# A mixer and expert layer: the way from the out projection to the first expert in another order, and the general path taken off the end of the expert stage

## The diff under test

Between the out projection and the first expert: `a2` and `sh2` (scale and shift of the norm) are made earlier. The shift's part of the router logits, before 16 matmuls with the shift broadcast over 128 rows and 2 with the bias, is now a column of 32 numbers (`shift logits`, ahead of the out projection), which VectorE spreads on a diagonal (`Jc`) and one matmul on all rows (`shifts`). The rows of `gate2` for the second bias are taken from `G2R`, which already exists, and `B2` lies on two groups of 32 partitions with 512 columns each. The split of the first bias into a high and a low part (`B1S`) moves into the out projection. `rms` goes ahead of the copy of `parts`, `posm` and `ST` ahead of `HL`. The first gather does all `HH` products, then all `HL` products. The bias and the first two units of expert 0 are multiplied ahead of the counts, the turned places and the gates. At the end of the expert stage VectorE decides on the general path ahead of the last expert's `ob`, which now stands in both branches; TensorE and ScalarE decide where they did. The diff is cut to this (indents are shortened, the general path's own body, which only renames its signal, is left out):

```diff
+def same(self):
+
 return self.sem, 1
...
+Jc = v1(rt + 672, 32, 0, 32)
...
-gT = v1(rt, 256, 0, 32)
+gT = v1(rt, 256)
...
-B2 = v1(o_ws + 1024, 1024, 0, 32)
+B2 = v1(o_ws + 1024, 512)
...
-for hf in range(2):
-    mod_row(hf, 2, hf).then_inc(*P.tick(("gate1", hf)))
-for g in range(2):
-    t = pe.matmul(PS[64 * g:64 * g + 64, 2, :], sel_w(2 + g)[:, 0:64], modr[:, 2, :], start=True, stop=True)
-t.then_inc(*P.tick("gate2"))
 for b, p0 in ((1, 64), (2, 0)):
     for cc in range(4):
         o = 8 * (b - 1) + 2 * cc
         t = pe.matmul(PS[:, 3, o:o + 2], modr[:, b, cc * 128:(cc + 1) * 128],
                       ident[:, p0:p0 + 64:32], start=True, stop=True)
 t.then_inc(*P.tick("mod2 turned"))
+for hf in range(2):
+    mod_row(hf, 2, hf).then_inc(*P.tick(("gate1", hf)))
+for g in range(2):
+    t = pe.matmul(PS[64 * g:64 * g + 64, 2, :], sel_w(2 + g)[:, 0:64], modr[:, 2, :], start=True, stop=True)
+t.then_inc(*P.tick("gate2"))
 pe.wait_ge(*done("Y"))
 for m in range(4):
     turn(lambda i, k: Y[:, i, k * 128:(k + 1) * 128], m, 4 + m, "y turned")
+pe.wait_ge(s_load["rw"], 16)
+pe.wait_ge(s_load["rb"], 16)
+pe.wait_ge(*done("s2"))
+for k in range(8):
+    pe.matmul(PS[0:32, 3, 64:65], rw[:, k, :], sh2[:, k:k + 1], start=k == 0, stop=False)
+pe.matmul(PS[0:32, 3, 64:65], rbrow, CT(C_ONE, 1, 0, 1), start=False, stop=True).then_inc(
+    *P.tick("shift logits"))
 pe.wait_ge(*done(("G1B", 1)))
 pe.wait_ge(*done("G2R"))
-pe.wait_ge(*done("s2"))
 for k in range(8):
     _, hi, lo, _, _ = piece("out", k)
     pe.wait_ge(*done(("out", "lo", k)))
...
         pe.wait_ge(*done(("yL", k // 2)))
     for ns in range(2):
         for i in range(2):
+            if k == 0 and (i, ns) == (1, 1):
+                pe.wait_ge(*done("Jc"))
             t = mm3(pe, PS[:, 2 * i + ns, :], yH[:, k, i * 128:(i + 1) * 128],
                     yL[:, k, i * 128:(i + 1) * 128], hi[:, ns * 512:(ns + 1) * 512],
                     lo[:, ns * 512:(ns + 1) * 512], k == 0, k == 7)
...
-pe.wait_ge(s_load["rw"], 16)
-pe.wait_ge(s_load["rb"], 16)
-for k in range(8):
-    pe.matmul(PS[:, 1, 64:96], sh2[:, k:k + 1].to_broadcast([128, 128]), rw[:, k, :], start=k == 0, stop=False)
-pe.matmul(PS[:, 1, 64:96], CT(C_ONE, 128, 0, 1), rbrow, start=False, stop=True).then_inc(*P.tick("shift logits"))
+pe.matmul(PS[:, 1, 64:96], CT(C_ONE, 128, 0, 32), Jc, start=True, stop=True).then_inc(*P.tick("shifts"))
 for k in range(8):
     pe.wait_ge(*done(("h2T", k)))
     q = 32 * (k % 4)
...
 for i in range(2):
     t = pe.matmul(PS[:, 1, i * 32:(i + 1) * 32], parts[:, i * 128:(i + 1) * 128], J, start=True, stop=True)
 t.then_inc(*P.tick("logits"))
-for hf in range(2):
-    t = pe.matmul(PS[0:32, 6 + hf, :], sel_w(2 + hf)[:, 0:32], modr[:, 2, :], start=True, stop=True)
-t.then_inc(*P.tick("gate2 rows"))
 pe.wait_ge(*done("chosen"))
 pe.matmul(PS[:, 2, 0:32], CT(C_T1), gt[:, 0, :], start=True, stop=True)
 pe.matmul(PS[:, 2, 32:64], ones, gt[:, 0, :], start=True, stop=False)
 pe.matmul(PS[:, 2, 32:64], CT(C_T1), gt[:, 1, :], start=False, stop=True).then_inc(*P.tick("places"))
-pe.matmul(PS[0:1, 3, 0:32], CT(C_ONE, 1), gt[:, 0, :], start=True, stop=False)
-pe.matmul(PS[0:1, 3, 0:32], CT(C_ONE, 1), gt[:, 1, :], start=False, stop=True).then_inc(*P.tick("counted"))
...
 
-pe.wait_ge(*done("B2"))
 pe.wait_ge(*done(("ST", 0)))
-pe.wait_ge(*done(("HL", 1)))
-for kk in range(4):
-    gather(0, kk, 4 + kk)
+pe.wait_ge(*done(("HH", 1)))
+for k in range(8):
+    for i in range(2):
+        pe.matmul(PS[:, 4 + k // 2, (k % 2) * 256:(k % 2) * 256 + 256], HH[:, i, k * 128:(k + 1) * 128],
+                  ST[:, i, :], start=i == 0 and k % 2 == 0, stop=False)
+for k in range(8):
+    for i in range(2):
+        pe.wait_ge(*done(("HL", i)))
+        t = pe.matmul(PS[:, 4 + k // 2, (k % 2) * 256:(k % 2) * 256 + 256], HL[:, i, k * 128:(k + 1) * 128],
+                      ST[:, i, :], start=False, stop=i == 1 and k % 2 == 1)
+    if k % 2:
+        t.then_inc(*P.tick(("gathered", 0, k // 2)))
+pe.wait_ge(*done("SB1 0"))
+pe.wait_ge(*done("B1S"))
+mlp1_bias(0, 0)
+for k8 in (0, 1):
+    pe.wait_ge(*done(("xgt", 0, 0)))
+    pe.wait_ge(*landed(("w1", 0, k8)))
+    mlp1(unit(("w1", 0, k8)), slots_of(0), 0, k8).then_inc(*P.tick(("w1", 0, k8)))
+pe.matmul(PS[0:1, 3, 0:32], CT(C_ONE, 1), gt[:, 0, :], start=True, stop=False)
+pe.matmul(PS[0:1, 3, 0:32], CT(C_ONE, 1), gt[:, 1, :], start=False, stop=True).then_inc(*P.tick("counted"))
 pe.wait_ge(*done("pos"))
 for i in range(2):
     t = pe.transpose(PS[0:32, 2, i * 128:(i + 1) * 128], posm[:, i, :], ident)
 t.then_inc(*P.tick("pos turned"))
-pe.wait_ge(*done("SB1 0"))
-pe.wait_ge(*done("B1S"))
-mlp1_bias(0, 0)
 pe.wait_ge(*done("posT"))
 pe.wait_ge(*done("cnt"))
 places(P, 0, ("placed", 0))
...
 for i in range(2):
     t = pe.transpose(PS[0:32, 2, 256 + i * 128:384 + i * 128], gate[:, i, :], ident)
 t.then_inc(*P.tick("gate turned"))
-for k8 in (0, 1):
-    pe.wait_ge(*done(("xgt", 0, 0)))
-    pe.wait_ge(*landed(("w1", 0, k8)))
-    mlp1(unit(("w1", 0, k8)), slots_of(0), 0, k8).then_inc(*P.tick(("w1", 0, k8)))
 pe.wait_ge(*done("gT"))
 here = pe.value_load(cnt[0:1, 0:1], min_val=0, max_val=256)
 second_gather(0, here > CAP)
...
-                if i:
-                    pe.wait_ge(*done(("acc", -1, 0)))
-                for ns in range(2):
-                    t = pe.matmul(PS[:, HB[h1][ns], :], gT[:, i * 128:(i + 1) * 128],
-                                  B2[:, ns * 512:(ns + 1) * 512], start=True, stop=True)
+                pe.wait_ge(*done(("acc", -1, 0) if i else "B2"))
+                for g in range(2):
+                    t = pe.matmul(PS[:, HB[h1][g], :], gT[64 * g:64 * g + 32, i * 128:(i + 1) * 128],
+                                  B2[64 * g:64 * g + 32, :], start=True, stop=True)
                 t.then_inc(*P.tick(("back", -1, i)))
...
 dve.tensor_scalar(gr, gr, 1.0 / 64, 1e-6, ALU.mult, ALU.add).then_inc(*V.tick("y means"))
+dve.wait_ge(*done("mod2 turned"))
+turned = PS[:, 3, 0:16].rearrange("p (b c q) -> p b q c", b=2, c=4)
+dve.scalar_tensor_tensor(out=a2.rearrange("p (q c) -> p q c", q=2), in0=turned[:, 1, :, :], scalar=1.0,
+                         in1=gcol[:, :, RID["norm2_g"]].rearrange("p (q c) -> p q c", q=2),
+                         op0=ALU.add, op1=ALU.mult).then_inc(*V.tick("a2"))
+dve.tensor_copy(sh2.rearrange("p (q c) -> p q c", q=2), turned[:, 0, :, :]).then_inc(*V.tick("s2"))
 dve.wait_ge(*done("y roots"))
 dve.reciprocal(gr, gr).then_inc(*V.tick())
 dve.wait_ge(*V.now())
...
-dve.wait_ge(*done("mod2 turned"))
-turned = PS[:, 3, 0:16].rearrange("p (b c q) -> p b q c", b=2, c=4)
-dve.scalar_tensor_tensor(out=a2.rearrange("p (q c) -> p q c", q=2), in0=turned[:, 1, :, :], scalar=1.0,
-                         in1=gcol[:, :, RID["norm2_g"]].rearrange("p (q c) -> p q c", q=2),
-                         op0=ALU.add, op1=ALU.mult).then_inc(*V.tick("a2"))
-dve.tensor_copy(sh2.rearrange("p (q c) -> p q c", q=2), turned[:, 0, :, :]).then_inc(*V.tick("s2"))
...
-for n in range(1, 8):
+    if m == 0:
+        dve.wait_ge(*done("shift logits"))
+        dve.tensor_tensor(Jc, ident[0:32, 0:32], PS[0:32, 3, 64:65].to_broadcast([32, 32]), ALU.mult).then_inc(
+            *V.tick("Jc"))
+for n in range(1, 4):
+    lo("out", n)
+for g in range(2):
+    p0 = 32 + 64 * g
+    dve.wait_ge(*done("B1H"))
+    dve.tensor_tensor(B1S[p0:p0 + 32, :], B1raw[p0:p0 + 32, :], B1S[p0:p0 + 32, :].bitcast(F32),
+                      ALU.subtract).then_inc(*V.tick("B1S"))
+for n in range(4, 8):
     lo("out", n)
...
-dve.wait_ge(*done("shift logits"))
+dve.wait_ge(*done("shifts"))
 dve.tensor_copy(cB, PS[:, 1, 64:96]).then_inc(*V.tick("cB"))
+rms("n2", None)
 dve.wait_ge(*done("slot1"))
 dve.wait_ge(*done("parts"))
 dve.tensor_copy(parts, PS[:, 0, 0:256]).then_inc(*V.tick("parts kept"))
-rms("n2", None)
...
 dve.tensor_tensor(gt, gt, eq, ALU.add).then_inc(*V.tick("chosen"))
+dve.wait_ge(*done("places"))
+dve.wait_ge(*done("chosen"))
+dve.tensor_tensor(posm, PS[:, 2, 0:64].rearrange("p (t n) -> p t n", t=2), gt, ALU.mult).then_inc(
+    *V.tick("pos"))
+
+def slots(Q, out, src, name):
+    dve.tensor_tensor(out, CT(C_IOTA, 64).rearrange("p (t q z) -> p t q z", t=1, q=1).to_broadcast(
+        [128, 2, out.shape[2], 64]), src.rearrange("p t (q o) -> p t q o", o=1).to_broadcast(
+        [128, 2, out.shape[2], 64]), ALU.is_equal).then_inc(*Q.tick(name))
+
+def picks(b):
+    slots(V, ST.rearrange("p t (q z) -> p t q z", q=4), posm[:, :, 4 * b:4 * b + 4], ("ST", b))
+
+dve.wait_ge(*done("pos"))
+picks(0)
 for i in range(2):
     dve.wait_ge(*done(("HH", i)))
     dve.scalar_tensor_tensor(out=HL[:, i, :], in0=X[:, i, :], scalar=rr[i], in1=HH[:, i, :].bitcast(F32),
                              op0=ALU.mult, op1=ALU.subtract).then_inc(*V.tick(("HL", i)))
-dve.wait_ge(*done("places"))
-dve.wait_ge(*done("chosen"))
-dve.tensor_tensor(posm, PS[:, 2, 0:64].rearrange("p (t n) -> p t n", t=2), gt, ALU.mult).then_inc(
-    *V.tick("pos"))
-
```

(167 more changed lines are left out.)

## The program it belongs to

```python
y = _rms(y.reshape(b, s, D_MIX // HEAD_DIM, HEAD_DIM)).reshape(b, s, D_MIX) * out_norm_g
x = x + gate1 * (y @ w_out)
h2 = rms_norm(x, norm2_g) * (1 + scale2) + shift2
logits = h2 @ router_w + router_b            # inside moe_ffn, with xt = h2
top_vals, top_idx = lax.top_k(logits, 4)
top_w = softmax(top_vals)
# for each of 32 experts, gate_e being 0 where a token did not choose it:
u = h2 @ w1 + b1                             # w1: 1024 x 2048
glu, lin = min(u[:, ::2], 7), clip(u[:, 1::2], -7, 7)
out = (glu * sigmoid(1.702 * glu) * (lin + 1)) @ w2 + b2   # w2: 1024 x 1024
acc = acc + gate_e[:, None] * out
x = x + gate2 * acc
```

## The kernel as it stood

| | |
|---|---|
| time, median of 3 runs | 1778.58 us (1777.73 to 1786.69) |
| the profiled execution: its own time, and its span | 1785.55 us, 1783.7 us |
| PE, DVE, ACT busy in the span | 1634.8, 678.7, 427.0 us |
| 195 to 227 us (out projection) | PE busy 29.61 us, granted clock 0.95, DMA 288 GB/s |
| 227 to 246 us (routing) | PE busy 15.34 us, granted clock 0.60, DMA 38 GB/s |
| 246 to 264 us (gather, start of expert 0) | PE busy 13.87 us, granted clock 0.76, DMA 10 GB/s |
| 264 to 300 us (experts 0 and 1) | PE busy 35.48 us, granted clock 1.00, DMA 383 GB/s |
| 300 to 400 us (experts) | PE busy 95.86 us, granted clock 0.95, DMA 417 GB/s |
| 400 to 1200 us (experts) | PE busy 741.18 us, granted clock 0.99, DMA 401 GB/s |
| 1242 to 1260 us (after the last expert) | PE busy 6.64 us, granted clock 0.62, DMA 201 GB/s |

### Profiler output for the unedited kernel

The page is one execution under the profiler, slowest core; times in us unless marked ns, Lnnn a source line. Parts: engine busy times, 40 slices in busy tenths (PEclk is TensorE's granted clock), DMA queues, the critical chain, the costliest instruction groups (busy, mean ns, idle before and its releaser), DMA issues. The chain is left out here.

```text
span 1783.7 us, 21589 instructions
## 1 busy us (share of the span) xinstructions
PE 1634.8 (92%) x8566; PEld 914.8 (51%) x8566; DVE 678.7 (38%) x933; ACT 427.0 (24%) x648; POOL 3.7 (0%) x10
## 2 busy tenths in 40 slices
PE   4999989999899998999999889886898999889998
PEld 1786653343233332433333222221866998679986
DVE  2554452232232222222222222221685665356654
ACT  2334421100011010011111010000724444344443
POOL 0000000000000000000000000000000000000000
PEclk9997979989999999899999999999898999989999
DMA  9564919997899999989999999999425555445540
GB/s 360 206 244 156 343 58 395 414 418 317 344 415 417 416 416 416 418 350 389 417 415 418 414 418 414 418 415 386 144 71 157 182 184 188 141 138 181 185 160 24
DMA packets 142336, 533.20 MB, mean 299 GB/s; under 512 B 9954, under 2 KB 60665, under 8 KB 106221
## 3 DMA queue, kind: packets, MB, share of 16 engines
q1 hardware_dynamic: 141900, 530.32, 76.3%
q0 software_dynamic: 288, 0.79, 0.1%
HBM read 530.02 MB, written 1.05 MB: 298 GB/s over the span
## 5 line engine op out<-in xcount | busy, mean ns | idle before, releaser
L760 PE MATMUL ps<-ring,arena 128*64 128x512 f32 x2176 | 525.6, 610 | 19.9 <-DMA ring<-in_w_mlp 16.7
L760 PEld LDWEIGHTS ps<-ring,arena 128*64 128x64 f32 x2176 | 139.0, 138 | 285.4 <-issue 228.8
L778 PE MATMUL ps<-ring,arena 128*64 128x512 f32 x1088 | 248.0, 599 | 22.5 <-DMA ring<-in_w_mlp 19.0
L1202 DVE TENSOR_TENSOR wl<-ring,wh 128x1024 fp32r<-128x1024 f32 x132 | 161.2, 1225 | 138.2 <-ACT wh L1854 138.2
L437 PE MATMUL ps<-hth,wh 128*128 128x256 f32 x704 | 199.3, 283 | 1.7 <-DVE htl L1705 1.7
L439 PE MATMUL ps<-hth,wl 128*128 128x256 f32 x704 | 200.0, 284 | 0.0
L438 PE MATMUL ps<-htl,wh 128*128 128x256 f32 x704 | 198.5, 282 | 0.0
L1551 DVE TENSOR_TENSOR arena<-ps,arena 128x1024 f32<-128x1024 f32 x70 | 85.6, 1225 | 280.2 <-PE ps L785 259.9
L1854 ACT ACTIVATE wh<-ring 128x1024 fp32r<-128x1024 f32 x132 | 139.0, 1058 | 150.2 <-PE ps L439 150.2
L778 PEld LDWEIGHTS ps<-ring,arena 128*64 128x64 f32 x1088 | 75.5, 137 | 188.6 <-issue 139.6
L1571 DVE TENSOR_TENSOR arena<-ps,arena 128x512 f32<-128x512 f32 x34 | 23.5, 692 | 352.7 <-PE ps L778 352.7
(11 more groups left out here) (362 smaller groups left out, 1794.2 us busy)
## 6 DMA issues: line engine op xcount, KB each, us to landing
ring<-in_w_mlp SPq DMA_DIRECT2D x384, 1024.0 KB, 19.4
ring<-in_w_ada SPq DMA_DIRECT2D x24, 1024.0 KB, 6.8
ring<-in_ffn_w_gate SPq DMA_DIRECT2D x22, 1024.0 KB, 5.3
ring<-in_ffn_w_up SPq DMA_DIRECT2D x22, 1024.0 KB, 5.4
ring<-in_ffn_w_down SPq DMA_DIRECT2D x22, 1024.0 KB, 4.9
ring<-in_w_in SPq DMA_DIRECT2D x12, 1024.0 KB, 11.8
ring<-in_w_in_ab SPq DMA_DIRECT2D x6, 1024.0 KB, 12.9
ring<-in_w_out SPq DMA_DIRECT2D x4, 1024.0 KB, 6.8
```

What stands on the lines that cost most here:

```text
L760: t = pe.matmul(PS[64 * g:64 * g + 64, HB[hb][ns], :], x[:, k8, :], u[:, f:f + 512], start=False, stop=k8 == 7)
L778: t = pe.matmul(PS[64 * g:64 * g + 64, 3, :], a4[:, kc, 64 * kg:64 * kg + 64], u[:, c, g * 512:(g + 1) * 512], start=k8 == 0, stop=k8 == 7)
L1202: dve.tensor_tensor(l, src, h.bitcast(F32), ALU.subtract).then_inc(*V.tick((st, "lo", n)))
```

## A guess before measuring

It took the expert stage as bound by transfers, with the first unit's release setting its end. 1778.58 - 6 (first expert) - 3.5 (end) = 1769 us; it predicted 1769.5 us, range 1764 to 1776 us.

## Measured

The edit hardly moved the run time (-0.27%).

| | before | after |
|---|---|---|
| median of 15 runs | 1782.17 us (1777.73 to 1786.99) | 1777.43 us (1775.23 to 1783.30) |
| ratio, with 95% interval | | 0.9973 (0.9960 to 0.9986) |
| the profiled execution's own time, and its span | 1785.55 us, 1783.7 us | 1775.24 us, 1773.4 us |

The change takes 4.8 us off (2.5 to 7.1 by the interval), half of the 9.1 us that were forecast. The median of before itself was 3.6 us higher over 15 runs than over the three that stood ahead of the prediction. The two profiled executions differ by 10.3 us, more than twice the measured difference, so this pair must not be read as the effect: that of before lies near the top of its runs, that of after near the bottom.

What follows compares the result with a forecast made beforehand.

Steps and rivals of the forecast that it cites:

- the moment at which the first unit of the ring comes free: Expert stage, bound by transfers at 417 GB/s: an earlier first unit carries to the stage's end almost one for one.
- 9 to 10 us would come off the road: Before the first expert: shift logits, gate rows, time before and in the gather, and TensorE's wait for `B1S` leave the path.
- the shift logits' 16 products: On the way to the first expert: the shift logits, 3.46 us, come off the path, nearly all of it.
- The 3.46 us of standing for the bias: Before the first expert's bias: TensorE's 3.46 us of standing for `B1S` comes off the path.
- 2 to 3 us would be given back: First expert: counts, turned places and gates follow the first two units with round trips to VectorE, costing about 2 to 3 us.
- the split of the first bias would delay a low part of the out projection: Out projection: `B1S`, 2.47 us, delays a low part by about 1 us.
- the 6 us forecast at the first expert: First expert: about 6 us left of the 9 to 10 us after what is given back.
- The 3.5 us forecast at the end: Last addition: VectorE's 6.40 us stand goes under `w2`; half the gain hidden by TensorE's and ScalarE's jumps, 3.5 us counted.
- The base: Whole kernel: the time before the change, 1778.58 us, from which the forecast's gains were subtracted.

Runs made afterwards that it cites:

- the new routing alone: Kernel before with new shift logits, gate rows from `G2R`, and VectorE's new order up to `HL`; bias, gather, units, end as before: 1780.70 against 1781.14 us, 0.9999.

## Afterwards

### Why the prediction was right or wrong

The main cause of the measured outcome is the road from the out projection to the first expert. With that part of the change alone the kernel took 1775.41 us against 1780.90 us (ratio 0.9966, 0.9950 to 0.9982); with only VectorE's decision on the general path moved (the end) it took 1780.33 us (ratio 0.9997, 0.9987 to 1.0007). The whole change has 0.9973. The direction was right and the size twice too large: 9.1 us forecast, 4.8 us measured.

- **That the moment at which the first unit of the ring comes free would carry through to the expert stage's end almost one for one: right in the main.** The road took 66.5 to 75.7 us in eleven traces, and the expert stage behind it 943.8 to 946.1 us in ten of them; the eleventh had 947.7 us behind a road of 70.4 us. SyncE's longest wait goes with the road: 36.8, 34.1 and 33.1 us in three traces with the road of before, 32.1 us in the kernel after, and 28.4 us in the kernel with the whole road and the first units multiplied late.
- **That 9 to 10 us would come off the road: too large.** Measured from the first product of the out projection to expert 0, the code of before takes 72.8, 74.1 and 75.7 us in three traces. With the whole road, and the first units where they were, it is 66.5 us. That is 7.6 us off the middle one, or 8.7 us without the 1.1 us that the moved bias costs in the out projection, and 1.7 us of it are shorter products of the second bias behind the first units, for which the forecast had no term. The terms were read from the one trace in which TensorE's clock was granted at 0.56 of full speed over 228 to 250 us: the shift logits' 16 products cost 3.46 us there and 1.87 us in the two others. The 3.46 us of standing for the bias is not of that kind. It was the same in every trace of a kernel that had it, and in the times it is the largest single step: the new routing alone was level with before (1780.70 against 1781.14 us, ratio 0.9999); with the bias moved too it was 1771.76 against 1780.62 us (ratio 0.9945, 0.9920 to 0.9970).
- **That 2 to 3 us would be given back, since counts, turned places and gates now stand behind the first two units: right in kind, too small.** With only that order undone, the road took 66.45 us where the four traces with it took 69.9 to 70.4 us, so it costs 3.6 us. The kernel was at 1771.58 us against 1781.14 us (ratio 0.9932, 0.9911 to 0.9953). A unit's place in the ring comes free only when both passes have ticked, so to multiply it earlier frees nothing. The old order hid TensorE's two decisions under four units in one piece (7.1 to 9.8 us over the traces); the new one puts a hole of 5.9 us between the second and the third unit, of which 1.1 us are a wait for the copied gates and 2.0 us the decisions; the small products fill the rest.
- **That the split of the first bias would delay a low part of the out projection by about 1 us: right**, 1.1 us.
- **So the 6 us forecast at the first expert were 4.1 us**, 74.1 to 70.0 us.
- **The 3.5 us forecast at the end: the step that failed.** VectorE had stood 6.40 us at its jump over the skipped general path, and the forecast halved that for the jumps of the other engines, by a guess. The last addition did start 5.5 us sooner after its engine was free (idle time 6.40 to 0.93 us), but the second block hardly did. TensorE jumps behind its last product, 6.14 us, then turns the convolution taps, VectorE copies them ahead of the statistics, and only then can the rows be normalized. From the first product of the last expert's way back to the second block's first turned product it was 12.52 us before, 12.06 after, and 11.10 with the end alone; the 1 us between the last two comes from a second stand of ScalarE, 2.55 us a little behind its jump, which is in the trace of the kernel after and in no other. With ScalarE's decision moved as well it was 10.99 us, so nothing more came of that. Only with the statistics ahead of the taps did it fall, to 8.59 us. In the times the end alone is 0.5 us, with an interval from 2.3 us faster to 1.2 us slower.
- **The base.** The terms, 6 and 3.5 us, add up to 9.5 us, and the time that was stated stands for 9.1. It started from 1778.58 us, the median of three runs; over 15 it was 1782.17 us. The 7.9 us by which the time of 1769.5 us was missed are 4.3 us of effect and 3.6 us of base; with either alone the time would still have lain under 1776 us, the upper end of what was forecast.

What stays open: in the times, the new routing alone gave 0.0 us (2.5 faster to 2.3 slower), and its two traces average 71.3 us, 2.9 us under the three of before. The two agree only at the edge of both spreads. And the 3.5 us by which the end was shortened in the trace with the statistics ahead of the taps are not seen in its ratio, 0.9967 against 0.9966 for the road alone, without an interval narrow enough to call them lost.

### What to carry to other kernels

Follow a released resource to its last condition before moving its first one: here the slot waits for a decision, and work put ahead of it only uncovers that decision. When one engine's jump is taken off the end, follow the next wait of every engine that makes the same jump; the gain is what the last of them leaves. When parts of a change are compared by the length of one stretch, cut the stretch where the part acts: the split gather (all products with the high part first, then those with the low part) looked worth 0.1 us over the whole road and was 1.5 us ahead at the first unit. And take the price of a TensorE instruction from a low-clock stretch only beside a second trace, since the same 16 products here cost 3.46 and 1.87 us, while a wait for another engine kept its 3.46 us in all of them.

### What the runs showed of the hardware

At a jump over the long skipped branch the engines stood 5.2 to 6.3 us in which the profile shows nothing that they waited for: VectorE 5.80 us before, ScalarE 5.47 and 5.6 us, TensorE 5.48, 6.14 and 6.3 us. VectorE's and ScalarE's stands were gone from the end when their decisions were moved; TensorE's decision was not moved, and its stand is put down to the jump by its place alone. The skips of short branches between units cost little where there was queued work above them: four units with two decisions between them ran in one piece in the seven traces that had this order (7.1 to 9.8 us), while with nothing queued two decisions took about 2.0 us, estimated from the end of the gates' copies (253.36 us) and the start of the next unit (255.39 us). The Trainium skill ("Runtime: NRT & Kernel Launch", section "Instruction fetch mechanics") says that a taken branch whose target lies outside the pages that an engine holds must fetch the target first, which stalls it; by that rule, the traces agree. The chain of waits of the kernel before and of the kernel after shows the two as follows, as "issue" ahead of the semaphore behind the jump (start, duration, what):

```profile
1241.57 5.80 issue
1247.38 0.02 DVEq L445
```

```profile
1231.06 5.19 issue
1236.25 0.02 ACTq L450
```

In the kernel after ScalarE stood another 2.55 us a few instructions behind its jump; in none of the ten other traces did it. I take it for a second fetch, but nothing here shows that.

The granted clock of one stretch of the same code was 0.56 and 0.77 in two executions of the kernel before, 0.77 and 0.61 in two of the routing's part, and the road's length moved by 2.9 and 2.6 us with it. The stretch is only a part of the road: with the end alone, whose road has the same code as before, it was 0.77 too and the road was 74.1 us, 1.3 us longer than the quicker of the two, of which 1.0 us is that the four units took 9.27 in place of 8.27 us at a granted clock of 0.72 in place of 0.86 from 250 to 262 us. The Trainium skill ("TensorE: Matmul & The Clock Gate", section "What's actually happening") says that the chip's look at activity runs freely and does not begin with the kernel; by that rule the moment of a change of clock differs between executions, and the traces agree.
